# Which cache rows a paged latent attention gathers: token rows in one unit of four, longer rows with the keys by feature in the other three

## The chip, the cores and the metric

The kernel runs on one core of a Trainium2 chip. The metric is the device time of one execution in microseconds (us), as the median of several runs. The engines are TensorE (PE, its weight loads apart as PEld), VectorE (DVE), ScalarE (ACT), GpSimd (POOL) and SyncE (SP). DMA transfers run on 16 DMA engines that serve all queues.

## The reference, cut to what matters

Two decoder layers work on one prompt of 512 tokens and on 8 sequences of 8 new tokens each. The part that the change touches is the attention of the new tokens over the cached past, in latent form:

```python
def mla_attend(q_lat, q_pe, q_pos, ckv, kpe, k_pos):
    s = (jnp.einsum("bqhc,bkc->bhqk", q_lat, ckv, preferred_element_type=jnp.float32)
         + jnp.einsum("bqhr,bkr->bhqk", q_pe, kpe, preferred_element_type=jnp.float32)) * MLA_SCALE
    s = jnp.where(k_pos[None, None, None, :] <= q_pos[None, None, :, None], s, -jnp.inf)
    p = jax.nn.softmax(s, axis=-1).astype(ckv.dtype)
    return jnp.einsum("bhqk,bkc->bqhc", p, ckv)
...
        ckv_past = cache_ckv[l, page_table].reshape(DB, past, KV_LORA)
        kpe_past = cache_kpe[l, page_table].reshape(DB, past, QK_ROPE)
```

Each sequence has 4096 cached tokens, in 32 pages of 128. A token has a latent row of 256 numbers, which is key and value at once, and a rotary key of 32. There are 8 heads, so a sequence has 64 query rows. All is float32.

## The kernel before

**Order of a layer.** Projections of both groups, then the sample attention, then the prompt attention, the gates and the output projection, and the feed-forward part. Each engine has its program written out by hand, and semaphores join them. A `meet` of PE, ACT and DVE stands ahead of the sample attention and behind it. The weight transfers of SP wait for the second `meet`, so none of them moves during the sample attention.

**Units.** The sample attention of a layer is a list of `NU2` = 32 units: 8 sequences, 4 units each. Unit `u` covers 1024 cached tokens of sequence `u // 4`, in two halves of 512. The softmax runs online: a unit's minimum of the negated scores is chained to the one before (`NMX`), and the output `OAC` is rescaled with each unit.

**Two kinds of rows.** The cache is laid out in two tensors of rows, one row for four tokens. A row of `cache_rows` has `ROW` = 1152 numbers: the four latent rows and the rotary keys by feature. A row of `cache_wide` has `FROW` = 2176 numbers: the same, and behind it the latent keys once more, by feature. One half of a unit is one indirect DMA of 128 such rows, one to a partition (L509).

- An even unit gathers token rows into one of three buffers `RAWT`. PE must turn the keys (`turn_keys`, L1149, 16 transposes), ACT and DVE copy them out of PSUM to `KT2`, and then PE scores them (`nope_scores`, L1173, and `rope_scores`, L1162). The scores lie in PSUM banks 0 and 1; banks 2 to 5 hold the turned keys.
- An odd unit gathers the longer rows into one of two buffers `RAWF`. PE scores straight from them (`scores_by_feature`, L1195): 9 groups of 8 matmuls with 32 rows each. The scores lie in banks 2 to 5. Because a page's features lie at one of four places in the partitions, the weights are the queries `QSF` and three copies of them, `QSR`, shifted by 32, 64 and 96 partitions, which ACT fetches with six DMAs at the start of the stage (L753); behind them on the same queue is the load of `WUK2` (L754).

**The stages of a unit.** PE makes the scores; DVE takes the minimum (`maximum`, L1713); ACT takes the exponential (L783) and the rescaling factor `AL` (L786) and then signals `s_exp`; PE turns the probabilities (`turn_probs`, L1179); ACT copies them to `PT`; PE multiplies them with the latent rows (`values`, L1210); DVE adds to `OAC`. PE's order is software-pipelined: the scores of unit `u` stand ahead of `values(u - 1)`, so that the latter covers DVE's and ACT's work on `u`. For an odd unit, PE does five of the nine groups, then waits for `s_exp` of the unit before and turns its probabilities, then does the other four groups. For an even unit it turns keys and probabilities in between each other.

**The gathers.** POOL issues them in the order of the units. It waits until the buffer is free (`pv_mm`, a semaphore with a credit), which for a unit with the longer rows is the end of `values(u - 4)` and for one with token rows the end of `values(u - 6)`. For the first units there are further waits: unit 1 for the `meet`, and units 2 and 3 for the scores of units 0 and 1 (`s_mm`):

```python
                    if 2 <= u < 4:
                        pool.wait_ge(S["s_mm"], l * NU2 + u - 1)
                    pool.wait_ge(S["pv_mm"], CREDIT["pv_mm"] + l * NU2 + u - (3 if u % 2 else 5))
                    past(pool)
                    source = cache_wide if u % 2 else cache_rows
```

Before unit 1, PE waits for the shifted queries (`qs_turned`); before it turns the probabilities of unit 0, for `in_set`, DVE's signal that `OAC` holds the part of the new tokens.

Of the kernel before, what the change touches and what calls it, by code (L numbers as in the profile page):

```python
# [12 lines left out]
P = 128  # L13
# [32 lines left out]
NT, NF = 3, 2  # L46
# [53 lines left out]
def build(nc, x_t, cache_rows, cache_wide, page_table, branch_in, w_uk, w_ukt, w_uv, state_ffn_t, params,  # L100
# [3 lines left out]
    with ctx:  # L104
# [73 lines left out]
        RAWT = [at(f"RAWT{n}", [P, 2, ROW], F32, o) for n, o in enumerate((r_z + 6 * TB, r_xs, r_xs + 2 * ROW * 4))]  # L178
        RAWF = [at(f"RAWF{n}", [P, 2, FROW], F32, o) for n, o in enumerate((r_xs + 4 * ROW * 4, r_w))]
        assert 4 * ROW * 4 + 2 * FROW * 4 <= 2 * DT * TB  # L180
# [77 lines left out]
        for name, n in CONST_COLS:  # L258
# [9 lines left out]
            "pv_mm": 2 * NT, "o_acc": 1,  # L268
# [6 lines left out]
        for names in (  # L275
# [21 lines left out]
                "g_landed0 g_landed1 g_landed2 g_landed3 g_landed4 qs_turned",  # L297
# [20 lines left out]
        def raw_of(u):  # L318

            return RAWF[u // 2 % NF] if u % 2 else RAWT[u // 2 % NT]  # L320

        def slot_of(u):

            return NT + u // 2 % NF if u % 2 else u // 2 % NT

        def landings(l, slot, u):

            return l * [slot_of(v) for v in range(NU2)].count(slot) + [slot_of(v) for v in range(u)].count(slot)
# [113 lines left out]
        def _(pool):  # L442
# [50 lines left out]
            for l in range(DEPTH):  # L493
                pool.wait_ge(S["yc"], l + 1)
                past(pool)

                for u in range(NU2):
                    b, j = u // 4, u % 4
                    if u == 1:
                        for other in ("met_pe", "met_act", "met_dve"):  # L500
                            pool.wait_ge(S[other], l * N_MEET + 1)
                    if 2 <= u < 4:
                        pool.wait_ge(S["s_mm"], l * NU2 + u - 1)
                    pool.wait_ge(S["pv_mm"], CREDIT["pv_mm"] + l * NU2 + u - (3 if u % 2 else 5))
                    past(pool)
                    source = cache_wide if u % 2 else cache_rows
                    for half in range(2):
                        g = b * NG + half * 4 + j
                        pool.indirect_dma_start(  # L509
                            raw_of(u)[:, half, :], None, source.rearrange("l n c -> (l n) c"),  # L510
                            bass.IndirectOffsetOnAxis(ap=IDXS[:, l, g:g + 1], axis=0))\
                            .then_inc(S[f"g_landed{slot_of(u)}"], 16)
                for n in range(NT + NF):
                    pool.wait_ge(S[f"g_landed{n}"], 32 * landings(l, n, NU2))
                past(pool)
                norm(l, 2 * l, M_OUT)
                norm(l, 2 * l + 1, M_DOWN[1])
# [3 lines left out]
        def _(act):  # L521
# [107 lines left out]
            for l in range(DEPTH):  # L629
# [135 lines left out]
                def keys(u):  # L765

                    for half in range(2):
                        act.wait_ge(S["kt_mm"], (l * NU2 + u) * 2 + 2 * half + 1)
                        copy(KT2[:, half, 0, :], PS[:, 2 + 2 * half, :]).then_inc(S["kt_act"], 1)
# [8 lines left out]
                def exponentials(u):  # L778
                    b, j = u // 4, u % 4
                    act.wait_ge(S["s_max"], l * NU2 + u + 1)  # L780
                    banks = 4 if u % 2 else 2
                    s0 = PS[:, 2:6, 0:P] if u % 2 else PS[:, 0:2, 0:256]
# [6 lines left out]
                for u in range(NU2):  # L789
                    if u % 2 == 0:  # L790
                        keys(u)
                        if u >= 1:
                            probs(u - 1)
                        exponentials(u)
                    else:
                        probs(u - 1)
                        exponentials(u)
# [143 lines left out]
        def _(pe):  # L941
# [84 lines left out]
            for l in range(DEPTH):  # L1026
# [126 lines left out]
                def rope_scores(u, pages):  # L1153

                    if pages[0] == 1:
                        pe.wait_ge(S["even_mm"], (l * NU2 + u) // 2 + 1)
# [42 lines left out]
                def scores(u):  # L1199
                    pe.wait_ge(S["kt_act"], (l * NU2 + u) + 2)  # L1200
                    nope_scores(u, 0)
                    pe.wait_ge(S["kt_dve"], (l * NU2 + u) + 2)
# [11 lines left out]
                def landed(u):  # L1214
                    pe.wait_ge(S[f"g_landed{slot_of(u)}"], 32 * landings(l, slot_of(u), u + 1))
# [15 lines left out]
                for u in range(0, NU2, 2):  # L1231
                    if u > 0:
                        landed(u)
# [158 lines left out]
        def _(dve):  # L1392
# [132 lines left out]
            for l in range(DEPTH):  # L1525
# [177 lines left out]
                def keys(u):  # L1703

                    for half in range(2):
                        dve.wait_ge(S["kt_mm"], (l * NU2 + u) * 2 + 2 * half + 2)
                        dve.tensor_copy(KT2[:, half, 1, :], PS[:, 3 + 2 * half, :]).then_inc(S["kt_dve"], 1)

                def maximum(u):
                    b, j = u // 4, u % 4  # L1710
                    dve.wait_ge(S["s_mm"], l * NU2 + u + 1)
                    s0 = PS[:, 2:6, 0:P] if u % 2 else PS[:, 0:2, 0:256]
# [25 lines left out]
                for u in range(1, NU2):  # L1738
                    if u % 2:
                        maximum(u)  # L1740
                        accumulate(u - 1)
                    else:
                        keys(u)
                        maximum(u)
                        accumulate(u - 1)
# [346 lines left out]
```

## Time and profile before

| | |
|---|---|
| median of 3 runs | 2348.63 us (2346.09 to 2349.78) |
| the profiled execution | 2335.97 us, of which its span is 2333.9 us |
| PE busy | 2198.3 us, 94% of the span |
| DVE, ACT, POOL busy | 1207.5, 851.7, 282.3 us |
| DMA | 287.48 MB, mean 123 GB/s |
| mean granted clock of TensorE | 0.968 |

The profile is of one execution. Its page gives the busy time of each engine, the span in 40 slices of 58 us with the granted clock and the DMA rate of each, the chain of work that ended last, and the costliest groups of instructions. The sample attention is the stage with the high DMA rates: about 141 to 352 us of the span in the first layer, and from about 1293 us in the second. Idle time of an engine that does not set the end costs nothing.

### The profile page before, as it was taken

The page shows a single profiled execution, that of the slowest core. Times are in us where ns is not written, and L with a number is a line of the kernel's source. Part 1 is how long each engine was busy: PE and PEld are TensorE (multiplying, and loading weights), DVE is VectorE, ACT ScalarE, POOL GpSimd, SP SyncE. Part 2 cuts the span into 40 slices and gives each one's busy share as a digit, 9 for nine tenths or more (in the row PEclk, how much of TensorE's full clock was granted, in tenths as well). Part 3 has the DMA queues.
Part 4 walks back from the last instruction along what each step waited for, and adds up shares of the span by engine and source line. Part 5 has one row for each costly group of instructions (what it writes and reads, how often), then busy time and mean ns, then how long its engine had stood idle before and what let it go on. Part 6 is the DMA issues. An engine that isn't in the chain of part 4 may idle for free.

```text
span 2333.9 us, 49234 instructions
## 1 busy us (share of the span) xinstructions
PE 2198.3 (94%) x20530; PEld 2023.7 (87%) x20530; DVE 1207.5 (52%) x1974; ACT 851.7 (36%) x1562; POOL 282.3 (12%) x285
## 2 busy tenths in 40 slices
PE   7989999999988999999999899899999889999997
PEld 7977767799988999999888677678999889999996
DVE  4743334433358762566667333344334677626665
ACT  4323333423235431333343233344323453313333
POOL 0022320000025000000240233100000340000002
PEclk9989998899999999999999899899999999999999
DMA  6257750022252222225332677400223422322251
GB/s 226 69 185 290 294 216 29 19 89 81 83 167 82 91 94 81 78 79 173 108 121 74 215 292 294 169 25 28 90 81 105 140 93 85 101 73 81 81 190 54
DMA packets 69349, 287.48 MB, mean 123 GB/s; under 512 B 8464, under 2 KB 13456, under 8 KB 60880
## 3 DMA queue, kind: packets, MB, share of 16 engines
q1 hardware_dynamic: 45360, 164.79, 21.9%
q0 software_dynamic: 18432, 109.06, 12.6%
q10 hardware_dynamic: 5408, 11.47, 1.6%
q8 instruction: 114, 1.87, 0.3%
q14 instruction: 35, 0.29, 0.0%
HBM read 277.25 MB, written 4.90 MB: 121 GB/s over the span
## 4 chain that ended last, share of the span: by engine, by line
PE 81%; DVE 7%; issue 4%; POOLq 3%; DMA 2%; ACT 2%; DVEq 1%; ACTq 0%; SPq 0%
PE PS L956 56%; PE PS L1210 5%; PE PS L1195 4%; PE PS L1149 2%; PE PS L1173 2%; DVE m_WL L1394 2%; POOLq L463 2%; PE PS L1331 1%; PE PS L1179 1%; PE PS L1309 1%; PE PS L1320 1%; DMA m_WS<-in_w_units 1%; POOLq L455 1%; PE PS L1162 1%; PE PS L987 1%
## 5 line engine op out<-in xcount | busy, mean ns | idle before, releaser
L956 PE MATMUL PS<-m_XH,m_WH 128*128 128x288 f32 x2560 | 734.5, 300 | 44.9 <-DVE m_WL L1394 26.9
L956 PE MATMUL PS<-m_XL,m_WH 128*128 128x288 f32 x2560 | 728.6, 298 | 0.0
L956 PE MATMUL PS<-m_XH,m_WL 128*128 128x288 f32 x2560 | 582.2, 297 | 0.0
L956 PEld LDWEIGHTS PS<-m_XH,m_WH 128*128 128x128 f32 x2560 | 487.7, 191 | 51.9 <-DVE m_WL L1394 34.4
L1394 DVE TENSOR_TENSOR m_WL<-m_WS,m_WH 128x1024 fp32r<-128x1024 f32 (+2 forms) x284 | 369.2, 1301 | 238.0 <-ACT m_WH L523 227.9
L956 PEld LDWEIGHTS PS<-m_XL,m_WH 128*128 128x128 f32 x2560 | 488.5, 191 | 0.9
L523 ACT ACTIVATE m_WH<-m_WS 128x1024 fp32r<-128x1024 f32 (+2 forms) x284 | 315.2, 1112 | 310.1 <-PE PS L956 286.0
L956 PEld LDWEIGHTS PS<-m_XH,m_WL 128*128 128x128 f32 x2560 | 427.8, 190 | 0.0
L956 PE MATMUL PS<-m_HH,m_WH 128*128 128x288 f32 x704 | 205.4, 299 | 5.5 <-DVE m_HL L1394 5.5
L956 PE MATMUL PS<-m_HL,m_WH 128*128 128x288 f32 x704 | 203.9, 298 | 0.0
L956 PE MATMUL PS<-m_HH,m_WL 128*128 128x288 f32 x704 | 181.2, 298 | 0.0
L454 POOL TENSOR_TENSOR m_XS<-m_X 128x288 f32<-128x288 f32 x8 | 6.5, 810 | 1367.2 <-DVE m_X L1443 1367.2
L956 PEld LDWEIGHTS PS<-m_HH,m_WH 128*128 128x128 f32 x704 | 134.7, 191 | 6.4 <-DVE m_HL L1394 6.0
L956 PEld LDWEIGHTS PS<-m_HL,m_WH 128*128 128x128 f32 x704 | 134.7, 191 | 0.4
L956 PEld LDWEIGHTS PS<-m_HH,m_WL 128*128 128x128 f32 x704 | 124.7, 191 | 0.0
L1878 DVE TENSOR_SCALAR m_CC<-m_EB,m_PARS 128x592 f32<-128x592 f32 x88 | 51.9, 590 | 135.5 <-ACT m_EB L523 135.5
L1713 DVE TENSOR_SCALAR_CACHE_REDUCE PS<-PS,m_NMX 128x512 f32<-128x512 f32 x64 | 48.6, 759 | 140.5 <-PE PS L1195 86.1
L862 ACT ACTIVATE m_SIG<-PS 128x576 f32<-128x576 f32 x48 | 31.3, 653 | 173.5 <-PE PS L956 173.5
L509 POOL DMA_INDIRECT m_RAWF<-in_cache_wide,m_IDXS x64 | 60.5, 945 | 250.2 <-PE PS L1210 191.5
L509 POOL DMA_INDIRECT m_RAWT<-in_cache_rows,m_IDXS x64 | 60.8, 951 | 245.5 <-issue 141.4
L783 ACT ACTIVATE m_PRB<-PS,m_NMX 128x512 f32<-128x512 f32 x64 | 44.0, 687 | 125.7 <-DVE PS L1713 125.7
L956 PE MATMUL PS<-m_MH,m_WH 128*128 128x288 f32 x256 | 78.7, 307 | 2.8 <-DVE m_ML L1394 1.6
(283 smaller groups left out, 3552.0 us busy)
## 6 DMA issues: line engine op xcount, KB each, us to landing
m_WS<-in_w_units SPq DMA_DIRECT2D x232, 512.0 KB
m_WS<-in_w_units SPq DMA_DIRECT2D x48, 704.0 KB
m_WS<-in_w_units SPq DMA_DIRECT2D x4, 576.0 KB
out_y<-m_X SPq DMA_DIRECT2D x8, 288.0 KB, 2.2
m_QSR<-m_QSF ACTq DMA_DIRECT2D x4, 384.0 KB, 8.3
m_BRI<-in_branch_in ACTq DMA_DIRECT2D x2, 760.0 KB, 4.4
m_CST<-in_consts SPq DMA_DIRECT2D x1, 1425.5 KB, 13.0
m_X<-in_x_t SPq DMA_DIRECT2D x4, 288.0 KB, 7.5
```

The lines of the kernel that those rows point to most:

```text
L463: ins = pool.drain()
L509: pool.indirect_dma_start(raw_of(u)[:, half, :], None, source.rearrange("l n c -> (l n) c"), bass.IndirectOffsetOnAxis(ap=IDXS[:, l, g:g + ...
L523: return nc.scalar.activation(out, in_, ACT.Copy)
L783: nc.scalar.activation(PRB[:, :].rearrange("p (j k x) -> p k j x", j=4, k=banks), s0.rearrange("p k (j x) -> p k j x", j=4), ACT.Exp, bias ...
L956: mm = pe.matmul(out(half), w(part, k), x(k)[:, half_of(half)], start=(k == 0 and part == 0 and x is xh), stop=(k == last and part == 1))
L1149: mm = pe.transpose(PS[:, 2 + 2 * half + ct, j * P:(j + 1) * P], raw_of(u)[:, half, c:c + P], ident)
L1173: mm = pe.matmul(PS[64 * half:64 * half + 64, k, 0:256], QSF[:, ct, q], keys[:, :, 2 * k:2 * k + 2, :], start=False, stop=(ct == KT - 1))
L1195: mm = pe.matmul(PS[64 * half:64 * half + 64, 2 + s, 0:P], weights, raw_of(u)[rows, half, at0:at0 + P], start=(g == 0), stop=(g == 8))
L1210: mm = pe.matmul(PS[64 * half:64 * half + 64, 7, 0:KL], PT[:, j, 64 * half:64 * half + 64], raw_of(u)[:, half, j * KL:(j + 1) * KL], start ...
L1394: return dve.tensor_tensor(out, x, hi.bitcast(F32), ALU.subtract)
L1713: dve.tensor_scalar(s0, s0, -SCALE, NMX[:, b, j:j + 1], ALU.mult, ALU.min, accum_out=NMX[:, b, j + 1:j + 2]).then_inc(S["s_max"], 1)
L1878: dve.tensor_scalar(cc, e[:, 2:CV], tap(2), PARS[:, bass.ds(l * NPAR + C_CB + c, 1)], ALU.mult, ALU.add)
```

## The change

Of the four units of a sequence, unit 0 (`u % 4 == 0`) still gathers token rows, now into a single buffer `RAWT`. Units 1, 2 and 3 gather the longer rows, each into its own of three buffers `RAWF`. So every gather waits for the end of `values(u - 4)`, and each of the four buffers has its own landing semaphore. In a layer 24 units in place of 16 are scored by feature.

On PE, a unit that follows another scored by feature (`u % 4` of 2 or 3) has a new order: it first waits for `s_exp` of the unit before, since both use PSUM banks 2 to 5, then turns its probabilities, and then does all nine groups of scores in a row. At the start of a layer's stage, unit 2 no longer waits for scores, so its gather follows that of unit 1 at once, and unit 3 waits for the scores of unit 0 rather than unit 1.

```diff
-NT, NF = 3, 2
+NF = 3
...
-        RAWT = [at(f"RAWT{n}", [P, 2, ROW], F32, o) for n, o in enumerate((r_z + 6 * TB, r_xs, r_xs + 2 * ROW * 4))]
-        RAWF = [at(f"RAWF{n}", [P, 2, FROW], F32, o) for n, o in enumerate((r_xs + 4 * ROW * 4, r_w))]
+        RAWT = at("RAWT", [P, 2, ROW], F32, r_z + 6 * TB)
+        RAWF = [at(f"RAWF{n}", [P, 2, FROW], F32, o) for n, o in enumerate((r_xs, r_xs + 2 * FROW * 4, r_w))]
...
-            "pv_mm": 2 * NT, "o_acc": 1,
+            "pv_mm": 3, "o_acc": 1,
...
-            return RAWF[u // 2 % NF] if u % 2 else RAWT[u // 2 % NT]
+            return RAWF[u % 4 - 1] if u % 4 else RAWT
...
-                    if 2 <= u < 4:
-                        pool.wait_ge(S["s_mm"], l * NU2 + u - 1)
-                    pool.wait_ge(S["pv_mm"], CREDIT["pv_mm"] + l * NU2 + u - (3 if u % 2 else 5))
+                    if u == 3:
+                        pool.wait_ge(S["s_mm"], l * NU2 + 1)
+                    pool.wait_ge(S["pv_mm"], CREDIT["pv_mm"] + l * NU2 + u - 3)
                     past(pool)
-                    source = cache_wide if u % 2 else cache_rows
+                    source = cache_wide if u % 4 else cache_rows
...
-                for u in range(0, NU2, 2):
-                    if u > 0:
-                        landed(u)
+                for u in range(1, NU2):
+                    landed(u)
+                    if u % 4 == 0:
                         rope_scores(u, (0, 2))
                         pe.wait_ge(S["s_exp"], l * NU2 + u)
                         turn_keys(u, 0)
@@
                         turn_keys(u, 1)
                         rope_scores(u, (1, 3))
                         scores(u)
-                        values(u - 1)
-                    landed(u + 1)
-                    if u == 0:
-                        pe.wait_ge(S["qs_turned"], (l + 1) * 96)
-                    scores_by_feature(u + 1, range(0, 5))
-                    pe.wait_ge(S["s_exp"], l * NU2 + u + 1)
-                    if u == 0:
-                        pe.wait_ge(S["in_set"], l + 1)
-                    turn_probs(u)
-                    scores_by_feature(u + 1, range(5, 9)).then_inc(S["s_mm"], 1)
-                    values(u)
+                    elif u % 4 == 1:
+                        if u == 1:
+                            pe.wait_ge(S["qs_turned"], (l + 1) * 96)
+                        scores_by_feature(u, range(0, 5))
+                        pe.wait_ge(S["s_exp"], l * NU2 + u)
+                        if u == 1:
+                            pe.wait_ge(S["in_set"], l + 1)
+                        turn_probs(u - 1)
+                        scores_by_feature(u, range(5, 9)).then_inc(S["s_mm"], 1)
+                    else:
+                        pe.wait_ge(S["s_exp"], l * NU2 + u)
+                        turn_probs(u - 1)
+                        scores_by_feature(u, range(0, 9)).then_inc(S["s_mm"], 1)
+                    values(u - 1)
+
```

The rest of the diff follows from this: ACT and DVE copy turned keys only for every fourth unit, and the counts of `kt_mm`, `kt_act`, `kt_dve`, `even_mm` and of the landings are adapted.

## Rows read from the trace of the kernel before

**Rows 1.** The profile's page: span, PE's total, DMA rate in 40 slices.
```profile
span 2333.9 us, 49234 instructions
...
PE 2198.3 (94%) x20530; PEld 2023.7 (87%) x20530; DVE 1207.5 (52%) x1974; ACT 851.7 (36%) x1562; POOL 282.3 (12%) x285
...
GB/s 226 69 185 290 294 216 29 19 89 81 83 167 82 91 94 81 78 79 173 108 121 74 215 292 294 169 25 28 90 81 105 140 93 85 101 73 81 81 190 54
```

**Rows 2.** Busy time by stretch, twelve pairs of units in either layer.
```profile
core 0: us, PE busy (x) PEld busy (x) DVE busy (x) ACT busy (x) POOL busy (x), PEclk, DMA share, GB/s
185.87:327.73 141.86, 141.86 (x2803) 103.45 (x2791) 50.97 (x120) 50.45 (x120) 45.30 (x49) 1.00 0.77 291
1339.60:1481.50 141.90, 141.90 (x2803) 103.08 (x2794) 50.97 (x120) 50.45 (x120) 45.48 (x48) 1.00 0.77 291
```

**Rows 3.** Timeline of weight loads, one odd and one even unit (start us, us).
```profile
243.97 0.13 PEld L1195 LDWEIGHTS PS<-m_RAWF,m_QSF 32*64 32x64 f32 x2 [0.39 <-issue]
...
245.47 0.42 PEld L1179 LDWEIGHTS PS<-m_CST,m_PRB 128*128 128x128 f32 x4 [0.17 <-issue]
...
249.09 0.21 PEld L1162 LDWEIGHTS PS<-m_RAWT,m_QSP 32*64 32x64 f32 x8 [0.39 <-issue]
...
255.78 0.14 PEld L1195 LDWEIGHTS PS<-m_RAWF,m_QSF 32*64 32x64 f32 x2 [0.39 <-issue]
```

**Rows 4.** Timeline, the last units of the first layer's list.
```profile
343.38 0.28 ACT L786 ACTIVATE m_AL<-m_NMX 128x1 f32<-128x1 f32 x1
343.71 0.42 PEld L1179 LDWEIGHTS PS<-m_CST,m_PRB 128*128 128x128 f32 x4 [0.48 <-ACT m_AL L786]
```

**Rows 5.** Busy time by stretch, while the DMA engines are full.
```profile
173.00:183.00 10.00, 9.77 (x216) 7.43 (x218) 2.81 (x6) 3.24 (x7) 2.84 (x4) 1.00 1.00 386
...
171.20:173.20 2.00, 0.03 (x2) 0.00 (x0) 0.61 (x2) 0.17 (x1) 0.95 (x1) 1.00 0.98 392
...
147.00:153.00 6.00, 5.76 (x39) 4.53 (x38) 2.98 (x13) 3.16 (x11) 0.00 (x0) 0.61 0.98 287
```

**Rows 6.** Timeline of POOL, one gather of longer rows, both halves.
```profile
256.68 0.94 POOL L509 DMA_INDIRECT m_RAWF<-in_cache_wide,m_IDXS  x1 [7.13 <-PE PS L1210]
...
257.93 0.95 POOL L509 DMA_INDIRECT m_RAWF<-in_cache_wide,m_IDXS  x1 [0.30 <-issue]
```

**Rows 7.** Gathers into m_RAWF, 185 to 335 us: from issue to landing.
```profile
DMA to landing us min/median/max: 5.5/6.9/8.7
```

**Rows 8.** Chain that ended last, first units of the first layer.
```profile
146.15 13.06 DMA m_QSR<-m_QSF
...
164.75 8.43 DMA m_RAWF<-in_cache_wide,m_IDXS
...
173.23 1.48 PE PS L1195 x79
...
178.35 0.38 PE PS L1162 x8
```

**Rows 9.** ACT's DMA queue (MB, share of 16 engines): 147:153, 154.6:158, 154.6:160.5.
```profile
q10 hardware_dynamic: 108, 0.38, 20.8%
...
q10 hardware_dynamic: 270, 0.69, 97.2%
...
q10 hardware_dynamic: 401, 0.93, 69.5%
```

**Rows 10.** Chain that ended last, first units of the second layer.
```profile
1317.09 8.46 DMA m_RAWF<-in_cache_wide,m_IDXS
...
1325.59 2.31 PE PS L1195 x80
...
1332.11 0.38 PE PS L1162 x8
```

**Rows 11.** Timeline of PE, the first turned probabilities of the second layer.
```profile
1313.23 0.52 PE L1179 MATMUL PS<-m_CST,m_PRB 128*128 128x128 f32 x3 [0.87 <-DVEq L1737]
```

**Rows 12.** Busy time by stretch, behind PE's wait in the second layer.
```profile
1325.60:1329.00 3.40, 3.40 (x92) 2.74 (x100) 0.00 (x0) 0.03 (x1) 2.75 (x3) 0.53 1.03 414
```

More of the change, by code:

```diff
@@ L318, in raw_of, with landings @@
         def raw_of(u):
-            return RAWF[u // 2 % NF] if u % 2 else RAWT[u // 2 % NT]
[L322 to L328, printed above, removed]
+            return RAWF[u % 4 - 1] if u % 4 else RAWT
+        def landings(l, u):
+            return (l * NU2 + u) // 4 + 1
         def meet(e, mine, l, k):
@@ L511, in _ @@
                             bass.IndirectOffsetOnAxis(ap=IDXS[:, l, g:g + 1], axis=0))\
-                            .then_inc(S[f"g_landed{slot_of(u)}"], 16)
-                for n in range(NT + NF):
-                    pool.wait_ge(S[f"g_landed{n}"], 32 * landings(l, n, NU2))
+                            .then_inc(S[f"g_landed{u % 4}"], 16)
+                for n in range(4):
+                    pool.wait_ge(S[f"g_landed{n}"], 32 * landings(l, NU2 - 4 + n))
                 past(pool)
@@ L767, in keys @@
                     for half in range(2):
-                        act.wait_ge(S["kt_mm"], (l * NU2 + u) * 2 + 2 * half + 1)
+                        act.wait_ge(S["kt_mm"], l * NU2 + u + 2 * half + 1)
                         copy(KT2[:, half, 0, :], PS[:, 2 + 2 * half, :]).then_inc(S["kt_act"], 1)
@@ L780, in exponentials @@
                     act.wait_ge(S["s_max"], l * NU2 + u + 1)
-                    banks = 4 if u % 2 else 2
-                    s0 = PS[:, 2:6, 0:P] if u % 2 else PS[:, 0:2, 0:256]
+                    banks = 4 if u % 4 else 2
+                    s0 = PS[:, 2:6, 0:P] if u % 4 else PS[:, 0:2, 0:256]
                     nc.scalar.activation(PRB[:, :].rearrange("p (j k x) -> p k j x", j=4, k=banks),
@@ L789, in _ @@
                 for u in range(NU2):
-                    if u % 2 == 0:
+                    if u % 4 == 0:
                         keys(u)
[L792 to L795, printed above, removed]
+                    if u >= 1:
                         probs(u - 1)
-                        exponentials(u)
+                    exponentials(u)
                 probs(NU2 - 1)
@@ L1214, in landed @@
                 def landed(u):
-                    pe.wait_ge(S[f"g_landed{slot_of(u)}"], 32 * landings(l, slot_of(u), u + 1))
+                    pe.wait_ge(S[f"g_landed{u % 4}"], 32 * landings(l, u))
                 landed(0)
@@ L1711, in maximum @@
                     dve.wait_ge(S["s_mm"], l * NU2 + u + 1)
-                    s0 = PS[:, 2:6, 0:P] if u % 2 else PS[:, 0:2, 0:256]
+                    s0 = PS[:, 2:6, 0:P] if u % 4 else PS[:, 0:2, 0:256]
                     dve.tensor_scalar(s0, s0, -SCALE, NMX[:, b, j:j + 1], ALU.mult, ALU.min,
@@ L1738, in _ @@
                 for u in range(1, NU2):
[L1739 to L1742, printed above, removed]
+                    if u % 4 == 0:
                         keys(u)
-                        maximum(u)
-                        accumulate(u - 1)
+                    maximum(u)
+                    accumulate(u - 1)
                 accumulate(NU2 - 1)
```

13 lines of the change are left out of this document (7 added, 6 removed).

## The prediction

> **What bounds the kernel now.** I read the page first. PE is busy for 2198 of 2334 us, and the DMA rate reaches 290 GB/s only in two places [rows 1]. Those are the sample attentions, the only stage that the change touches. There I asked for the busy time by stretch: over twelve pairs of units PE is busy in all of 141.86 us, so a pair takes 11.82 us; the second layer has the same; the DMA engines are busy 77% of it at 291 GB/s [rows 2]. So in the steady part PE sets the pace, and the gathers are hidden with a quarter of the DMA time to spare. What must be asked is what a unit costs PE with either kind of rows, and whether three gathers of longer rows in four still hide.
>
> **A unit on PE.** The timeline gives both kinds [rows 3]. From the odd unit's first score at 243.97 us to the even unit's first at 249.09 is 5.12 us: scores of the odd unit, turned probabilities and `values` of the unit before. From there to the next odd unit at 255.78 is 6.69 us. So a unit of token rows costs 1.57 us more, though it has fewer matmuls: 32 of its instructions are 128-row transposes and full-height products.
>
> An odd unit behind another one has a new order. The split of its scores goes, and with it one gap of 0.17 us [rows 3]. In exchange PE must wait for `s_exp` of the unit just scored before it may overwrite banks 2 to 5; only `values` lies between. The trace shows this very sequence once per layer, at the end of the list: the factor `AL` is done at 343.66, and PE starts to turn probabilities at 343.71, after 0.48 us without a load [rows 4], where the gap behind `values` is 0.39 us without this wait [rows 3]. So the chain over DVE and ACT is covered but for 0.09 us. The unit costs 5.12 - 0.17 + 0.09 = 5.04 us. Bounds: 5.04, and 5.3 if the second wait ahead of it (the landing) opens another gap of the 0.17 kind and the one gap that goes is not won.
>
> Behind the waiting PE nothing else is late: DVE's and ACT's next work on the unit is that of the scores to come, and ACT's copy of the probabilities (0.6 us) lies under 2.5 us of scores. What the change removes on ACT and DVE, the copies of turned keys, lay beside PE and is worth nothing by itself.
>
> A group of four units then costs 6.69 + 5.12 + 5.04 + 5.04 = 21.89 us, against 2 x 11.82 = 23.64: **1.75 us less**. A layer has eight groups; seven of them run in the steady pattern, in two layers 14: 14 x 1.75 = **24.5 us less**.
>
> **Do the gathers still hide?** A unit of longer rows is 256 rows of 2176 x 4 bytes, 2.23 MB; one of token rows is 1.18 MB. A group needs 6.82 MB now and 7.86 MB then. Where gathers queued up, the engines moved 386 GB/s over 10 us at a full share [rows 5]. At that rate the group takes 20.4 us, under the 21.9 us of PE; it would reach PE's 21.9 us only at 359 GB/s, and 23.6 us, no gain at all, at 333 GB/s. The mean rate goes from 291 to 359 GB/s, so the spare time shrinks from 23% to 7%.
>
> Here a page speaks against the change. The Trainium skill, "DMA: Bandwidth & Descriptors", section "Where 436 GB/s comes from", says that for transfers from HBM the memory side binds, at about 358 GB/s for a core. By it, as an estimate, a group would take 22.0 us of DMA and the gathers would set the pace. The trace disagrees: its full stretch ran at 386 GB/s [rows 5].
>
> The latency is tighter than the rate. A buffer is free when `values(u - 4)` ends, and is read two units later. `values` of an odd unit ends at 255.78, where the next scores begin [rows 3]; POOL starts at 256.68, 0.9 us behind, and issues the second half 1.25 us later [rows 6]. A half lands 5.5 to 8.7 us after its issue, the median 6.9 [rows 7]; with the first halves near 5.9 the second ones lie near 7.9. That makes 0.9 + 1.25 + 7.9 = 10.05 us on average and 10.85 at worst. Today the two units between take 11.8 us. In the new order the gather for unit 3 of a sequence has units 1 and 2 between, 5.12 + 5.04 = 10.16 us; those for units 1 and 2 have a token unit in between and keep 11.7. So unit 3 may wait 0 to 0.7 us in each group. In its favour: behind today's gather that of a token unit follows at once and shares the engines, which it won't for unit 3. I take 0.1 us, 14 x 0.1 = **1.4 us more**, bounds 0 and 9.8.
>
> **The start of each layer.** Three things change here.
>
> 1. The gather of unit 2 is issued right behind that of unit 1, while ACT's queue still fetches the shifted queries. PE waits for them now: they land at 159.21 us [rows 8]. Beside a gather ACT's queue moves 0.38 MB in 6 us, 63 GB/s; alone it moves 0.69 MB in 3.4 us, 203 GB/s. At 154.6 us, when unit 1's gather is nearly in, it has 0.93 MB to go [rows 9], of which the last 0.52 MB are `WUK2`. So 0.4 MB of queries remain: 2.0 us alone, 6.5 us beside the gather of unit 2, some 4.5 us later. Bounds are 0 (the queries keep their rate) and 10 (they wait for the whole gather, 2.23 MB at 224 GB/s, what is left of the 287 GB/s [rows 5]). I take **4.0 us more** in each layer. In the second layer PE, having done five groups, waits 0.87 us more for DVE's `in_set` [rows 11]; that wait is swallowed, so there it is 3.1.
> 2. Unit 3's gather is issued on the scores of unit 0 and no longer of unit 1. It lands at 173.18 and at 1325.55 [rows 8, 10]; PE has nothing to do for the 2.0 us before [rows 5], and I take the same for the second layer. Then it is hidden: **2.0 us less** in each layer.
> 3. Unit 2 becomes one by feature: 6.69 - 5.04 and the 0.08 of unit 3, **1.7 us less** in each layer.
>
> TensorE's clock: after that wait in the second layer it ran at its lower level, 1.2 GHz, for 3.4 us (granted 0.53) [rows 12], and the stretch from unit 3's first score to unit 4's took 6.52 us where the first layer's took 5.12 [rows 8, 10]: 1.4 us. This goes. In exchange PE's wait for the queries grows by 4 us, and a fall behind it costs 1.4 us, or 2.8 if it lasts twice as long. I take **2.0 us more** in each layer. In the first layer the same wait of 2 us was followed by the full clock [rows 5], so the fall is not certain; bounds 0 and 2.8.
>
> First layer: +4.0 - 2.0 - 1.7 + 2.0 = +2.3. Second: +3.1 - 2.0 - 1.7 - 1.4 + 2.0 = 0.0. Together **2.3 us more**.
>
> **Sum.** -24.5 + 1.4 + 2.3 = -20.8 us. The sum is made in the profiled execution of 2335.97 us, which would become 2315. The median of the runs is 2348.63, 12.7 us above it; I carry the difference over and predict **2328 us**, 0.9% less.
>
> **The rivals.**
>
> *The gathers become the bound, mildly.* For it: the DMA share would be 93%, unit 3's slack is about nothing, and the landing of a gather has a tail. If the full rate is 350 GB/s, or unit 3 waits 0.7 us each time, a group takes 22.4 to 22.7 us: 0.9 to 1.2 less than now, 13 to 17 in all, and with the start 2334 to 2338 us. Against it: 386 GB/s in the full stretch. By the rule quoted above from the Trainium skill ("DMA: Bandwidth & Descriptors", "Where 436 GB/s comes from") this rival would be the outcome.
>
> *The start costs nothing.* The queries land as before, unit 3's wait is gone and the clock stays up: 24.5 plus 3.7 in the first layer and 5.1 in the second, 33 us less, 2315 us. Against it: both queues share full engines there [rows 9].
>
> *Slower than before.* The place is the landing of the longer rows. If three long gathers in a row run at less than 333 GB/s, PE's wait takes back all that the scores give; at the 291 GB/s that the stage moves on average today [rows 2] a group would take 27.0 us, 14 x 3.4 = 47 us more, 2396 us in all; at 320 GB/s 24.6, +13 us, 2364. Against it: today's 291 is PE's demand and not the engines' limit, with a share of 77%. It decides once unit 3, or any of the three, waits 1.7 us a group in the steady part.
>
> *Nothing measurable.* It lies between these two, where the waits eat 1.3 to 1.75 us a group.
>
> **Chances.** The forecast (2320 to 2334) 0.60; mild bound by gathers (2334 to 2344) 0.19; cheap start (2312 to 2320) 0.10; no difference 0.04; slower 0.07. A measurement of this kernel can tell about 0.2% (5 us) from no change. Faster 0.89, within 0.2% 0.04, slower 0.07. The range 2315 to 2341 leaves out the tail of the cheap start and the two last cases, and takes in the bounds of unit 3's wait (9.8 us) and most of those of the start.
>
> **What the changed profile would show.** In the steady part a period of four units of 21.9 to 22.1 us, PE busy in nearly all of it, DMA share 0.93 at about 357 GB/s. The third unit by feature is the one that waits for a landing, if any does; that wait should be under 0.3 us. The gap behind `values` ahead of the second and third unit by feature is about 0.5 us of the weight loads' time, released by `AL`. PE's wait for the shifted queries ends near 163 us and near 1315 us; none for unit 3's first landing. The prediction is wrong if landings of longer rows hold PE up by more than 0.6 us a group, if an odd unit behind another costs over 5.3 us, or if the queries come over 6 us late.

## The result, and the profile after

The change makes the kernel slower: 2400.28 us in the median of 10 runs (2382.97 to 2412.05), against 2350.16 us for the kernel before (10 runs, 2336.20 to 2353.54). The ratio is 1.0212, with a 95% interval of 1.0181 to 1.0243, so about 50 us are lost where 21 were to be won.

The page of the profiled execution (2397.0 us, mean granted clock 0.957):

```profile
span 2395.2 us, 52272 instructions
...
PE 2208.9 (92%) x22066; PEld 2030.9 (85%) x22066; DVE 1185.4 (49%) x1942; ACT 834.0 (35%) x1530; POOL 282.8 (12%) x285
...
q0 software_dynamic: 18432, 125.84, 14.4%
...
q8 instruction: 126, 2.06, 0.4%
```

The span is 61 us longer, but PE is busy for only 11 us more than in [rows 1], with 1536 more matmuls. So most of the loss is idle time of PE. (The profiled execution of the kernel before was 14 us under its median, so some 12 of the 61 us lie outside the two stages.) The busy time by stretch says where: first the whole stage of either layer, then six groups in the first layer, then the time right behind PE's wait for the shifted queries. The columns are those of [rows 2].

```profile
142.00:376.00 234.00, 200.30 (x4518) 144.75 (x4518) 63.43 (x166) 61.63 (x154) 58.51 (x62) 0.93 0.76 276
1327.00:1558.00 231.00, 201.50 (x4518) 146.21 (x4518) 63.50 (x166) 61.62 (x154) 58.71 (x62) 0.92 0.78 279
185.00:335.00 150.00, 132.43 (x3114) 95.40 (x3113) 39.97 (x101) 41.42 (x101) 42.60 (x46) 0.95 0.81 300
164.50:171.00 6.50, 6.50 (x164) 5.12 (x163) 0.84 (x2) 1.11 (x2) 0.00 (x0) 0.65 0.95 388
```

The same two stages of the kernel before:

```profile
141.20:348.10 206.90, 200.25 (x3748) 146.09 (x3749) 74.58 (x182) 70.30 (x170) 58.51 (x62) 0.98 0.74 271
1292.70:1502.00 209.30, 202.83 (x3749) 147.52 (x3749) 74.57 (x182) 70.31 (x170) 58.74 (x62) 0.96 0.73 267
```

The stages grow by 27.1 and 21.7 us. PE's busy time stays within 1.4 us, and its idle time goes from 6.7 and 6.5 us to 33.7 and 29.5. In the steady part PE, which had been busy in all of [rows 2], is idle for 17.6 of 150 us, while the DMA engines are busy for 81% at 300 GB/s and not for the 93% at 357 that I forecast. Both have time to spare, so neither PE's work nor the gathers set the pace.

The waits of PE between 130 and 1600 us (engine, line and what it waited for; us in total, times, the longest) name neither an engine nor a gather for the largest of those in this stage:

```profile
PE PS L1188 <- issue: 35.1, 21, 3.3
...
PE PS L1188 <- DMA m_QSR<-m_QSF: 10.0, 2, 5.7
...
PE PS L1203 <- issue: 7.6, 4, 3.0
```

"issue" means that PE waited for nothing that the profile shows. 43 us of such gaps lie in the scores by feature (L1188) and in `values` (L1203); the kernel before has none there of a size that this list shows. The chain of waits shows one gap (start us, us, what):

```profile
197.47 0.63 PE PS L1172 x4
198.10 1.53 PE PS L1188 x82
199.63 3.31 issue
202.94 1.85 PE PS L1188 x59
204.79 2.77 PE PS L1203 x16
```

The gap stands between matmul 82 and 83 of one unit's scores. This unit's waits all stand ahead of its first matmul, so its rows have landed and its banks are free, and nothing in the program can hold it there. What arrives meanwhile is on the DMA queues: from 196.0 to 199.4 us the gathers' queue is alone, and from 199.4 to 203.0 us it is not (packets, MB, share of 16 engines):

```profile
q0 software_dynamic: 158, 1.24, 94.1%
```

```profile
q0 software_dynamic: 234, 1.06, 87.2%
q8 instruction: 1, 0.02, 1.7%
```

q8 is a queue of the kind "instruction". Over 150 to 375 us it reads

```profile
q8 instruction: 35, 0.57, 1.0%
```

so a packet is 16 KB, and there is one for each 256 instructions recorded on PE (4487 matmuls and 4485 weight loads in the same 225 us). That they are PE's instructions shows in experiment 5 below, which changes only PE's program: with a third fewer of them there are 24 packets in the same stretch. By windows of a quarter of a microsecond, such a packet begins 2.5 us before the end of this gap, to within 0.3 us. The same holds for eight further gaps of PE in this kernel, from 0.9 to 3.1 us long, and for seven in the kernels of experiments 4 and 7 below: 2.25 to 2.75 us from a packet's beginning to the next matmul, for short and long gaps alike, where packets are some 6 us apart. From this I conclude that PE was waiting for the instructions in them.

The trace records a float32 matmul of the scores or of `values` as two matmuls and two weight loads: `scores_by_feature` is 72 matmuls in the program and 144 pairs in the trace. A transpose is one pair. These counts gave the theories.

### The profile page after: what moved, and what is told of

Same layout as the page of the kernel before. It is cut to its first block, busy times and chain, and to the rows that moved or that the text cites. A ratio compares the mean times of both kernels' runs of the same rounds, so it can differ in the third digit from the quotient of the medians.

```text
span 2395.2 us, 52272 instructions
## 1 busy us (share of the span) xinstructions
PE 2208.9 (92%) x22066; PEld 2030.9 (85%) x22066; DVE 1185.4 (49%) x1942; ACT 834.0 (35%) x1530; POOL 282.8 (12%) x285
## 4 chain that ended last, share of the span: by engine, by line
PE 78%; DVE 7%; issue 5%; DMA 3%; POOLq 2%; ACT 2%; DVEq 1%; ACTq 0%; POOL 0%; SPq 0%
PE PS L949 55%; PE PS L1188 5%; PE PS L1203 5%; DVE m_WL L1391 2%; POOLq L459 2%; PE PS L1172 1%; PE PS L1328 1%; DMA m_QSR<-m_QSF 1%; PE PS L1142 1%; PE PS L1166 1%; DMA m_RAWF<-in_cache_wide,m_IDXS 1%; PE PS L1306 1%; DVE m_X L1423 1%; DMA m_WS<-in_w_units 1%; PE PS L1317 1%
## 5 line engine op out<-in xcount | busy, mean ns | idle before, releaser
L1188 PE MATMUL PS<-m_RAWF,m_QSF 32*64 32x128 f32 x1536 | 119.6, 288 | 21.2 <-issue 11.2
L1188 PE MATMUL PS<-m_RAWF,m_QSR 32*64 32x128 f32 x4608 | 120.7, 287 | 13.8 <-issue 13.6
L505 POOL DMA_INDIRECT m_RAWF<-in_cache_wide,m_IDXS x96 | 90.7, 945 | 269.8 <-PE PS L1203 186.8
L1188 PEld LDWEIGHTS PS<-m_RAWF,m_QSR 32*64 32x64 f32 x4608 | 99.6, 135 | 20.1 <-issue 19.2
```

The costliest lines, as they stand in the source:

```text
L505: pool.indirect_dma_start(raw_of(u)[:, half, :], None, source.rearrange("l n c -> (l n) c"), bass.IndirectOffsetOnAxis(ap=IDXS[:, l, g:g + ...
L1188: mm = pe.matmul(PS[64 * half:64 * half + 64, 2 + s, 0:P], weights, raw_of(u)[rows, half, at0:at0 + P], start=(g == 0), stop=(g == 8))
```

## The theories and the experiments

- **Instruction supply.** A unit scored by feature is 164 pairs, 328 instructions, in some 5.1 us; one with token rows is 68 pairs, 136 instructions, in 6.69. A pair of units before is then 464 instructions in 11.82 us, 39 a us ([rows 2] has 2803 + 2791 in 141.86 us, the same). The new group is 68 + 3 x 164 = 560 pairs, 1120 instructions, and in the forecast 21.89 us would need 51 a us. PE did 6227 in 150 us, 41.5 a us. On this theory PE runs out of instructions.
- **The gathers alone.** 15% more bytes at full engines hold up PE, or the fetch of its instructions, whatever their number is.
- **Late landings.** The longer rows of units 1 to 3 come too late. The list of waits already speaks against it: between 165 and 370 us PE waits 0.6 us for `RAWF`.

The periods of a group below are read from POOL's timeline, from the first gather of token rows of one group to that of the sixth behind it, divided by six. In the changed kernel these stand at 172.16 and 333.62 us: 26.9 us a group.

**1. The gathers of the change, with the order of scores as before.** Units 1, 2 and 3 gather the longer rows, but unit 2 is scored from turned keys, which it has too. Buffers and waits of the gathers are those of the change, its early gathers at the start of a layer too.

```diff
--- before
-                    source = cache_wide if u % 2 else cache_rows
+                    source = cache_wide if u % 4 else cache_rows
...
-            return RAWF[u // 2 % NF] if u % 2 else RAWT[u // 2 % NT]
+            return RAWF[u % 4 - 1] if u % 4 else RAWT
```

> The gathers are those of the changed kernel (buffers, order, waits, 7.86 MB a group of four units), but PE, ACT and DVE work as before: unit 2 of a sequence gathers longer rows and is scored from its token part by turned keys. Theory I (PE runs out of instructions in mid-run, because units by feature in a row use up instructions faster while the fuller DMA engines bring new ones later): PE's stream is as before, so only a few such gaps, under 5 us a layer; the time is that of before plus some 4 us a layer at the start (queries later) plus its clock, 2352 to 2368 us. Theory II (the fuller DMA engines alone delay the instruction fetch, whatever PE runs): gaps of the same size as in the changed kernel, some 20 us a layer, 2385 to 2410 us. Theory III (late landings of the longer rows): PE waits for m_RAWF by over 1 us a group.

Measured: 2356.67 us (8 runs), ratio 1.0051 (1.0033 to 1.0069). All bytes of the change, and a fourth of its loss, in which some 4 us of longer waits for the shifted queries are counted (5.8 us in both layers, before 2.2).

```profile
200.00:320.00 120.00, 117.17 (x2215) 84.20 (x2206) 41.91 (x99) 41.45 (x99) 36.07 (x39) 1.00 0.89 328
```

The engines moved 328 GB/s at a share of 0.89, more than in the changed kernel, and PE was busy for 98% of the time. Its gaps named "issue" at L1195 come to 5.1 us in both layers. A group took 24.5 us where two pairs took 23.6. So the gathers alone do not do it.

**2. The order of scores of the change, with fewer bytes.** Unit 2 of the first sequence and units 1 and 3 of all gather longer rows. The other units 2 gather token rows into the same buffer and are scored by feature from what lies there, so the bytes are those of the kernel before.

```diff
--- after
-                    source = cache_wide if u % 4 else cache_rows
+                    wide = u % 2 == 1 or u == 2
+                    source = cache_wide if wide else cache_rows
+                    width = FROW if wide else ROW
...
-                            raw_of(u)[:, half, :], None, source.rearrange("l n c -> (l n) c"),
+                            raw_of(u)[:, half, 0:width], None, source.rearrange("l n c -> (l n) c"),
```

> PE, ACT, DVE and POOL work as in the changed kernel, but unit 2 of a sequence gathers only the token part of its rows, except for the first sequence of a layer; it is scored from what lies in the rest of the buffer, so its scores are not those of the reference. A group moves 6.82 MB as before. Theory I (both are needed): the gaps without a reason shrink to under 5 us a layer, period of a group 21.9 us, 2325 to 2340 us. Theory II (DMA load alone): the same, 2325 to 2335. Theory IV (the rate of PE's instructions alone outruns the fetch, whatever the gathers do): gaps of some 20 us a layer stay, 2380 to 2405 us. Theory III (late landings): 2325 to 2335.

Measured: 2382.18 us (4 runs), ratio 1.0163 (1.0130 to 1.0195), 26.6 us a group.

```profile
185.00:335.00 150.00, 129.84 (x3137) 92.94 (x3135) 38.71 (x99) 39.74 (x98) 41.62 (x44) 0.95 0.72 257
```

```profile
PE PS L1190 <- issue: 33.8, 21, 4.4
```

The engines are busy for 72% of the time, less than before the change, and yet the gaps are the same: 21 of them, 33.8 us. 41.8 instructions a us, as in the changed kernel. Three quarters of the loss come with the order of scores and without the bytes.

**3. Unit 2's gather later.** It undoes the start of the layer: unit 2 waits for the scores of unit 0, and the queries of ACT's queue have the engines to themselves.

```diff
--- after
-                    if u == 3:
+                    if u == 2:
                         pool.wait_ge(S["s_mm"], l * NU2 + 1)
```

> The changed kernel, but the gather of unit 2 waits for the scores of unit 0, as it did before the change; unit 3's follows it at once. The shifted queries then land as before (PE's wait for them 1.5 us and 0.7 us instead of 5.7 and 4.3), so if the early gather of unit 2 costs what the traces say, it is 4 to 6 us a layer faster than the changed kernel, 2388 to 2394 us; the gaps without a reason stay at some 20 us a layer. If the early gather costs nothing by itself, it is 2400 us, or slower where unit 2 or 3 then lands late.

Measured: 2395.71 us (4 runs), ratio 1.0209 (1.0179 to 1.0239); its interval holds the ratio of the change, so no gain is shown where 4 to 6 us a layer were expected.

```profile
PE PS L1188 <- issue: 35.1, 19, 4.4
...
PE PS L1172 <- DMA m_RAWF<-in_cache_wide,m_IDXS: 8.0, 6, 2.6
```

The wait for the queries is gone, and in its place PE waits for unit 2's rows. The 35.1 us of gaps stay.

**4. Nearly no gathers.** Only the first four units of a layer gather; all later ones work on what lies in the buffers. The program of PE is that of the change.

```diff
--- after
-            return (l * NU2 + u) // 4 + 1
+            return l + 1
...
-                for u in range(NU2):
+                for u in range(4):
```

> The changed kernel, but only the four units of the first sequence of each layer gather their rows; the other 28 units are worked on what lies in the buffers, so 14/16 of the gathered bytes are left out and the sample attention's results are not those of the reference. PE's instructions are the same. Theory I/II (the fetch of PE's instructions is late because the gathers fill the DMA engines): without gathers no gap without a reason, a group of four units takes 21.9 us, and the time is 24.5 us less than before but for the start (+8 to 12): 2325 to 2336 us. Theory IV (PE uses up instructions faster than any fetch brings them, gathers or not): the gaps stay, 2380 to 2400 us.

Measured: 2334.72 us (7 runs), ratio 0.9942 (0.9921 to 0.9963); 22.6 us a group, from the first scores of token rows at 182.36 and 318.10 us.

```profile
185.00:335.00 150.00, 143.37 (x3731) 104.11 (x3730) 47.22 (x121) 48.85 (x121) 0.00 (x0) 1.00 0.01 3
```

```profile
PE PS L1188 <- issue: 12.8, 12, 1.3
```

```profile
221.26 1.99 PE PS L1188 x122
223.25 1.19 issue
224.44 0.65 PE PS L1188 x19
```

The gaps are still there, with the DMA engines at 1%: the same place in the midst of a unit's scores, but 1.1 us each on average and 1.3 at most, where the changed kernel has 1.7 and 3.3. PE now did 49.7 instructions a us. So even with idle engines the stage as a whole doesn't reach the 51 of the forecast, and beside gathers it gets 41 to 42 a us. But 51 is no fixed limit: one whole group ran without such a gap, its 1120 instructions in 21.40 us, 52 a us.

```profile
182.36:203.76 21.40, 21.16 (x564) 15.53 (x568) 7.09 (x18) 7.33 (x18) 0.00 (x0) 1.00 0.02 4
```

Its chain also shows what a unit by feature behind another costs without gathers, from 194.13 to 199.00 us, 4.87 us:

```profile
194.13 0.63 PE PS L1172 x4
194.76 2.25 PE PS L1188 x140
197.00 1.88 PE PS L1203 x16
198.88 0.12 issue
199.00 0.63 PE PS L1172 x4
```

**5. The same scores in fewer instructions.** Two neighbouring groups of features go into one matmul of 256 columns, over the same columns of rows in all: 40 matmuls a unit in place of 72. The kernel leaves out the right scores: the products of the second group land in columns that nobody reads. The gathers, waits and buffers are those of the change.

```diff
--- after
-                    for g in groups:
+                    for g in [g for g in groups if g % 2 == 0]:
+                        n = P if g == 8 else 2 * P
...
-                                mm = pe.matmul(PS[64 * half:64 * half + 64, 2 + s, 0:P], weights,
-                                               raw_of(u)[rows, half, at0:at0 + P], start=(g == 0), stop=(g == 8))
+                                mm = pe.matmul(PS[64 * half:64 * half + 64, 2 + s, 0:n], weights,
+                                               raw_of(u)[rows, half, at0:at0 + n], start=(g == 0), stop=(g == 8))
```

> The changed kernel with all its gathers, but the scores by feature take two groups in one matmul of 256 columns: 40 matmuls and weight loads in place of 72, of about the same time on PE's array (the second group's product lands in columns that nobody reads, so the scores are not those of the reference). The bytes and PE's array time stay, only the number of instructions falls, by 64 of some 190 in a unit by feature. If the rate of PE's instructions makes the gaps (theories I and IV): the gaps without a reason fall under 5 us a layer, a group takes 22 to 23 us, 2330 to 2345 us. If the gathers alone make them (II), or the array itself: gaps of some 20 us a layer stay, 2385 to 2405 us.

Measured: 2323.15 us (4 runs), ratio 0.9890 (0.9860 to 0.9920); 22.2 us a group. It is faster than the 2330 to 2345 us expected.

```profile
185.00:320.00 135.00, 126.39 (x2260) 86.57 (x2260) 43.20 (x110) 44.03 (x109) 46.16 (x49) 1.00 0.96 358
```

No gap named "issue" is left among PE's waits in this stage, at 33.5 instructions a us, though the engines move 358 GB/s at a share of 0.96, the heaviest load of all these kernels. What PE waits for now is what the forecast had named, the landing for a third unit by feature. Its chain:

```profile
185.83 0.94 POOL m_RAWF L505
186.77 0.30 issue
187.08 8.95 DMA m_RAWF<-in_cache_wide,m_IDXS
196.03 0.04 issue
196.08 0.66 PE PS L1172 x4
```

```profile
PE PS L1172 <- DMA m_RAWF<-in_cache_wide,m_IDXS: 18.3, 19, 2.5
```

18.3 us over 14 groups is 1.3 us a group. These units are shorter on PE as well (their scores take 2.13 us, those of the changed kernel 2.63), so less lies between the two ends of a gather than in the changed kernel. That its own wait would be smaller is an inference; no run has the change without gaps and without shorter scores.

**6. Both together.** The wide matmuls of 5 and the few gathers of 4.

> The changed kernel with both: only the first sequence of each layer gathers, and the scores by feature take two groups in one matmul of 256 columns; most of the gathered bytes and the right scores are left out. Neither gaps for instructions nor waits for landings should be left in the steady part: a group of four units in 21.9 us or a little less, 18 us less than with all gathers in the waits for m_RAWF alone, 2303 to 2318 us. If a group takes over 22.5 us here, my price of a unit by feature behind another was wrong too.

Measured: 2307.40 us (4 runs), ratio 0.9825 (0.9797 to 0.9854).

```profile
185.00:320.00 135.00, 132.54 (x2368) 90.62 (x2372) 45.39 (x116) 47.05 (x116) 0.00 (x0) 1.00 0.01 2
```

PE is busy for 98% of the time and no gap is left; the expectation holds. Its scores take 2.13 us for 80 recorded matmuls (`PE PS L1189 x80`), the same as beside the gathers in experiment 5. A group here takes 21.1 us, so the gathers cost experiment 5 about 1.1 us a group. With 4 and 5 this makes a square of medians in us, each beside its own runs of the kernel before (2348.5 to 2350.2):

| | gathers of the change | nearly none |
|---|---|---|
| 72 matmuls a unit | 2400.3 | 2334.7 |
| 40 matmuls a unit | 2323.2 | 2307.4 |

Taking the gathers away gives 66 us with many instructions and 16 with few; taking instructions away gives 77 us beside gathers and 27 without. A sum of two separate costs would give the same in each line. The loss of the change sits in the one corner where both meet.

**7. More instructions in the kernel before.** Each matmul of `scores_by_feature` is split in two of 64 columns. Data, gathers, waits and order are those of before.

```diff
--- before
-                                mm = pe.matmul(PS[64 * half:64 * half + 64, 2 + s, 0:P], weights,
-                                               raw_of(u)[rows, half, at0:at0 + P], start=(g == 0), stop=(g == 8))
+                                for n0 in (0, 64):
+                                    mm = pe.matmul(PS[64 * half:64 * half + 64, 2 + s, n0:n0 + 64], weights,
+                                                   raw_of(u)[rows, half, at0 + n0:at0 + n0 + 64],
+                                                   start=(g == 0 and n0 == 0), stop=(g == 8 and n0 == 64))
```

> The kernel before, its gathers and its order, but each matmul of the scores by feature is split into two of 64 columns: 144 matmuls and weight loads in an odd unit in place of 72, of the same columns in all. If the rate of PE's instructions makes the gaps, they appear here too, in the kernel before, in mid-run of the scores and of about 1 to 4 us each, 15 to 40 us a layer in all, and the time is 2400 us or more; a part of it is the unit itself, which is longer where the array can't take a matmul of 64 columns in half the time. If the gaps come from anything else that the change brought (units by feature back to back, the new buffers, the fuller engines), there is none here.

Measured: 2506.65 us (4 runs), ratio 1.0680 (1.0640 to 1.0720).

```profile
200.00:320.00 120.00, 110.98 (x2904) 85.65 (x2895) 34.01 (x80) 33.46 (x80) 28.19 (x30) 1.00 0.62 229
```

The waits from 130 to 1700 us, since the second stage lasts to 1664 here:

```profile
PE PS L1196 <- issue: 41.5, 28, 3.4
...
PE PS L1212 <- issue: 5.3, 2, 4.9
```

```profile
222.14 0.11 PE PS L1179
222.25 2.52 issue
224.77 0.49 PE PS L1179 x3
```

The kernel that had no such gaps has 41.5 us of them in the split scores once it issues 48.3 instructions a us, with the engines at 62%, and 55.6 us with those in its other lines of the stage. One of them stands inside the four transposes of `turn_probs`, lines that the edit did not touch. The gaps are a third of the 163 us. The rest is mostly PE's busy time, 109 us more in the two stages, of which a lower clock (granted 0.90 and 0.87, before 0.98 and 0.96) has its part. A matmul of 64 columns took PE about what one of 128 took (78 in 1.58 us, 20 ns each; in the changed kernel 136 in 2.63 us, 19 ns), and 144 more of them in each of 32 units are some 92 us. Whether the array or the supply sets those 20 ns, this run can't tell.

**8. Unit 3's gather earlier, in the kernel before.** One term of the forecast's start by itself.

```diff
--- before
                     if 2 <= u < 4:
-                        pool.wait_ge(S["s_mm"], l * NU2 + u - 1)
+                        pool.wait_ge(S["s_mm"], l * NU2 + 1)
```

> The kernel before, but the gather of unit 3 waits for the scores of unit 0 in place of unit 1, as in the changed kernel. If the price of that wait was read rightly, PE's 2.0 us for unit 3's first landing goes in each layer, and 1.4 us of the lower clock in the second: 4 to 5.5 us less than before, ratio 0.998. If the earlier gather delays the rest of the start, it is the same as before.

Measured: 2339.49 us (9 runs) against 2348.53, ratio 0.9975 (0.9960 to 0.9991). It is the fastest of the kernels here that leave nothing out, if by little. PE's wait of 2.0 us for unit 3's first landing [rows 5] is gone; the chain shows `values(1)` at L1210 behind unit 2's scores, and by the timeline unit 3's first score starts at 172.54 us, with no idle time ahead of it:

```profile
169.01 1.88 PE PS L1173 x16
170.89 1.75 PE PS L1210 x16
```

## Why the prediction was wrong

**The step that failed** is in the part on a unit: "The unit costs 5.12 - 0.17 + 0.09 = 5.04 us", and with it the group of 21.89 us. Each term was PE's working time, and the sum took for granted that PE gets its instructions as fast as it can work them off. It even noted that a token unit costs more "though it has fewer matmuls", and did not ask what the many of the other kind cost in instructions. The supply is the term that was missing. Its demand was readable in the rows at hand: [rows 2] has 39 recorded instructions a us, the new group asks for 51. That 51 is too much, no row of before shows; it should have been a bound of unknown cost. What the runs showed in its place: 41.5 instructions a us and 3.1 us of gaps a group beside gathers, and none of these gaps with 736 instructions a group in place of 1120.

What the group is made of in the changed kernel, in the stretch 185 to 335 us:

- PE's work, 21.89 us by the forecast. The chain shows a unit by feature behind another that has no gap of the listed size:

```profile
224.64 0.63 PE PS L1172 x4
225.27 2.63 PE PS L1188 x136
227.91 1.88 PE PS L1203 x16
229.78 0.12 issue
229.90 0.30 PE PS L1172
```

  From 224.64 to 229.90 is 5.26 us: the upper bound of 5.3 and not the 5.04 that I took. Two such units a group make 0.4 us. The token unit kept its 6.7. Without gathers the same sequence took 4.87 us (experiment 4), less than my 5.04; of the difference of 0.39 us, 0.38 lie in the scores (2.63 us against 2.25), spread over hesitations too short to be listed as gaps. With the wide matmuls the scores took 2.13 us with gathers and without. That the hesitations are instructions too, late by a little, fits this, but no run shows it.
- Gaps: 17.6 us in 150, that is 5.6 groups, 3.1 us each.
- The clock: granted 0.95, so a tenth of the 150 us at half speed, where work takes twice its time. That is at most 7.5 us, 1.3 a group. Before, it was at its full level throughout [rows 2].

21.9 + 0.4 + 3.1 + 1.3 = 26.7 us, measured 26.9.

**The layer.** For the first layer: eight groups by 1.75 give -14, gaps +23.0, sixteen dearer units +3.5, the queries +4.3, unit 3's wait -2.0. That is +14.8 of the measured +27. The granted clock fell from 0.98 of 207 us to 0.93 of 234: 25 us more at half level, worth up to 12, which is what remains. PE's busy time says the same: -14 + 3.5 + 12 is +1.5, measured +0.05. The clock's part is argued from these means and sized by what was left over; no run took it apart from the gaps.

**Do the gathers hide?** By their rate, yes, as forecast: 358 GB/s at a share of 0.96 in experiment 5, with PE busy for 94% of the time. Of the rule in the Trainium skill ("DMA: Bandwidth & Descriptors", "Where 436 GB/s comes from") the runs say the same as [rows 5] did for short stretches: 388 GB/s right behind the queries in the changed kernel, and 377 from 185 to 205 us in experiment 5, above its 358. Over the 135 us of experiment 5 the mean was 358 itself, with the engines at 0.96; no run shows more over so long a time, so as a lasting rate the figure is not refuted. By their landings less well: I took 0.1 us a group for unit 3's landing, with bounds 0 and 0.7; experiment 5 shows 1.3, at a group that is about as long as the forecast one. With the engines at 0.96 rate and latency can't be told apart there. A second half took 8.95 us, above the 8.7 of [rows 7]. In the changed kernel this wait is 0.6 us in a layer, probably because the gaps leave the landings more time.

**The start.** The queries were late by 4.3 and 3.6 us more (PE's wait grew from 1.46 to 5.74 and from 0.72 to 4.28), forecast 4.0 and 3.1. The clock fell behind that wait: granted 0.65 over 6.5 us, 4.6 of them at half level and worth 2.3, forecast 2.0. Both came near. That the loss can be undone was not claimed, and experiment 3 shows that it only changes its name. Unit 3's wait had about its price: experiment 8 was expected to give 4 to 5.5 us, and its ratio is 5.9 us of 2348.5, with an interval of 2 to 9 (the medians lie 9 apart).

**The rivals.** My slower rival gave nearly the right time, 2396 us, by luck, for its mechanism was wrong: it had the longer rows land too late. In the changed kernel PE waited 0.6 us for them in a whole layer. A forecast of a loss needs its cause as much as one of a gain: the cure for late rows would have been fewer bytes, and experiment 2 shows that this leaves three quarters of the loss. With a third fewer instructions a group (experiment 5: 736 for 1120) the change has a ratio of 0.989, near the 0.991 that I predicted, though that kernel has a cheaper unit (5) and a dearer landing than the forecast, and leaves work out.

**The fetch of instructions.** PE's gaps come to 43 us, at 41.5 instructions a us, and the nine that were followed up end 2.5 us behind the beginning of a packet of the instruction queue. The Trainium skill, "Runtime: NRT & Kernel Launch", section "Instruction fetch mechanics", says that instructions come in blocks of 16 KiB, 256 of them, over a DMA queue of the sequencer, and that this is mostly hidden. The trace agrees on the block (16 KB and 256 recorded instructions a packet) and disagrees on "hidden": the forecast asked for 51 instructions a us, PE got 41.5 of them beside gathers and 49.7 without, and what was missing stood in gaps.

**What stays open.** Why a packet begins late. Its own time is about 1 us (1.0% of 16 engines over 225 us, 35 packets), the 2.5 us from its beginning to the next matmul are the same with and without gathers, and at 51 instructions a us one is needed each 5.0 us; still PE runs dry. By elimination it is the beginning that full engines put off, and even with idle ones it comes too late. What it waits for, and how far ahead the fetch can run, no row shows. Nor is the "ceiling" a single number: 48.3 a us came through beside gathers at a share of 0.62, with gaps, and 41 to 42 at 0.72 to 0.81. The demand is uneven, too: the scores of a unit by feature are 288 instructions in about 2.7 us, its other 40 take as long, and in the new order such runs are longer (144 recorded matmuls at once, where the kernel before has 80 and 64). Experiments 2, 5 and 7 change the mean and the length or density of these runs together; which of them empties the supply is not told apart.

## What to carry to other kernels

Before a step on TensorE is priced by the durations of its matmuls, count what the trace records (matmuls and weight loads, two pairs for a float32 matmul that isn't a transpose), divide by the new time, and compare with the highest rate that the trace shows without gaps; here 39 a us ran smoothly at a DMA share of 0.77 and 51 did not. It is a warning and not a limit: with the same instructions beside engines at 0.89, experiment 1 had 6 us of gaps. Packing the array with small matmuls saves its time but not its instructions. A gap named "issue" in the midst of one line's matmuls, with a packet of the instruction queue inside or just ahead of it, was here an engine without instructions, and longer beside busy DMA engines.

## What the runs showed of the hardware that was not expected

- PE's instructions come as 16 KB packets, one for 252 to 259 recorded instructions (150 to 375 us, all ten kernels). PE got 49.7 a us with idle DMA engines and 41.5 to 41.8 beside gathers at a share of 0.72 to 0.81.
- The gaps are at most 1.3 us without gathers and up to 3.3 to 4.9 beside them. From the beginning of an instruction packet to PE's next matmul it is 2.25 to 2.75 us in 16 of 16 gaps, of three kernels. The traces have 92 such gaps of 0.8 us and more in the changed kernel and experiments 2, 3, 4 and 7; 91 end 2.2 to 2.9 us behind the beginning of a packet, one 3.2 us.
- A matmul of 32 rows took 16 ns at 128 columns without gathers (experiment 4), 19 beside them, and 20 at 64 columns: the halves saved nothing.
- The 16 DMA engines moved 358 GB/s in the mean of 135 us (share 0.96), 377 over 20 us (share 1.00), and 388 over 6.5 us (0.95).
